# Prompt tiles of a two-layer hybrid encoder: probabilities times values as one float32 product

### What does this kernel compute?

```python
logits = jnp.einsum('bqgrd,bqkgd->bqgrk', qg, k_g).astype(jnp.float32) * ATTN_SCALE
logits = jnp.where(sel_ok[:, :, None, None, :], logits, NEG_INF)
probs = jax.nn.softmax(logits, axis=-1).astype(v_all.dtype)      # float32
out = jnp.einsum('bqgrk,bqkgd->bqgrd', probs, v_g)
```

### What was edited?

For the cores with prompt tiles, the values are kept in one float32 array, unscaled, in place of two float16 halves. The transposed probabilities are copied out of PSUM once, by ScalarE, as float32, and this copy frees the bank. VectorE has no low half to make, of either. The value product is one float32 matmul per 128 keys and head in place of three float16 ones. The core with the sampled stream is left as it was.

```diff
-        V16 = sb("V16", [P, -(-keys_n // P), 2, P], f16)
+        if sampled:
+            V16 = sb("V16", [P, -(-keys_n // P), 2, P], f16)
+        else:
+            V32 = sb("V32", [P, n_all, P])
...
+                                if sampled:
+                                    nc.scalar.activation(V16[:, value_at(u), 0], KVS[u % 3][:, P:2 * P], ACT.Copy, scale=V_SCALE).then_inc(S("vhi"), 1)
+                                else:
+                                    nc.scalar.activation(V32[:, value_at(u)], KVS[u % 3][:, P:2 * P], ACT.Copy).then_inc(S("vhi"), 1)
...
-                                dve.wait_ge(S("vhi"), u + 1)
-                                nc.vector.scalar_tensor_tensor(V16[:, gate_order[u], 1], KVS[u % 3][:, P:2 * P], V_SCALE, V16[:, gate_order[u], 0], ALU.mult, ALU.subtract)
...
-            PT, AT = [q.bitcast(f16) for q in Q5[0:3]], Q5[3]
+            PT, AT = [q.bitcast(f16) if sampled else q for q in Q5[0:3]], Q5[3]
...
-            MIXED = 0.5 * UNIT * H_SCALE / (P_SCALE * V_SCALE)
+            MIXED = 0.5 * UNIT * H_SCALE / (P_SCALE * V_SCALE if sampled else 1.0)
...
-                            nc.scalar.activation(hi, src, ACT.Copy, scale=P_SCALE).then_inc(S("phi"), 1)
+                            if sampled:
+                                nc.scalar.activation(hi, src, ACT.Copy, scale=P_SCALE).then_inc(S("phi"), 1)
+                            else:
+                                nc.scalar.activation(hi, src, ACT.Copy).then_inc(b.freed, 1)
...
-                        elif what[0] == "P":
+                        elif what[0] == "P" and sampled:
                             m, b, src, hi, lo = group_at(*what[1:])
                             dve.wait_ge(S("phi"), m + 1)
                             nc.vector.scalar_tensor_tensor(lo, src, P_SCALE, hi, ALU.mult, ALU.subtract).then_inc(b.freed, 1)
...
-                            for x, y in ((0, 0), (0, 1), (1, 0)):
+                            if not sampled:
+                                last = nc.tensor.matmul(o.ap[:, out], PT[m % 3][:, j * P:j * P + P], V32[:, kt, at],
+                                                        start=kt == 0, stop=(kt + 1) * P == length(t))
+                            for x, y in ((0, 0), (0, 1), (1, 0)) if sampled else ():
```

More of the change, by code:

```diff
@@ L559, in _ @@
                                 act.wait_ge(b.freed, b.n + 1)
-                                nc.scalar.activation(V16[:, value_at(u), 0], KVS[u % 3][:, P:2 * P], ACT.Copy, scale=V_SCALE).then_inc(S("vhi"), 1)
+                                if sampled:
+                                    nc.scalar.activation(V16[:, value_at(u), 0], KVS[u % 3][:, P:2 * P], ACT.Copy, scale=V_SCALE).then_inc(S("vhi"), 1)
+                                else:
+                                    nc.scalar.activation(V32[:, value_at(u)], KVS[u % 3][:, P:2 * P], ACT.Copy).then_inc(S("vhi"), 1)
                             if i > LAG:
@@ L662, in _ @@
                                 nc.vector.tensor_reduce(KSS[:, 2 * u:2 * u + 2], heads(KSQ, 2, HD), AX.X, ALU.add).then_inc(S("ksq"), 1)
-                                dve.wait_ge(S("vhi"), u + 1)
-                                nc.vector.scalar_tensor_tensor(V16[:, value_at(u), 1], KVS[u % 3][:, P:2 * P], V_SCALE, V16[:, value_at(u), 0], ALU.mult, ALU.subtract)
+                                if sampled:
+                                    dve.wait_ge(S("vhi"), u + 1)
+                                    nc.vector.scalar_tensor_tensor(V16[:, value_at(u), 1], KVS[u % 3][:, P:2 * P], V_SCALE, V16[:, value_at(u), 0], ALU.mult, ALU.subtract)
                             if i > LAG:
@@ L872, in _ @@
                                 act.wait_ge(b.freed, b.n + 1)
-                                nc.scalar.activation(V16[:, gate_order[u], 0], KVS[u % 3][:, P:2 * P], ACT.Copy, scale=V_SCALE).then_inc(S("vhi"), 1)
+                                nc.scalar.activation(V32[:, gate_order[u]], KVS[u % 3][:, P:2 * P], ACT.Copy).then_inc(S("vhi"), 1)
                             if s < n_all:
@@ L2169, in group_at @@
                     k, w = min(keys_in(t, kts[-1]), P), len(kts) * P
-                    return m, b, b.ap[0:k, 0:w], PT[m % 3][0:k, 0:w], PT[m % 3][0:k, 512:512 + w]
+                    return m, b, b.ap[0:k, 0:w], PT[m % 3][0:k, 0:w], PT[m % 3][0:k, 512:512 + w] if sampled else None
                 @block.scalar
```

### Where does the old version spend its time?

One profiled execution on the slowest core, in us unless ns is written; L12 is line 12 of the kernel. 1 busy time (PEld: TensorE's weight loads), 2 busy tenths in 40 slices (PEclk: granted clock), 3 DMA queues, 4 the chain that ended last, 5 costly groups with the idle time before them and its releaser, 6 DMA issues. The chain is left out here.

```text
span 1136.9 us, 16232 instructions; the slowest of 8 cores (34.7 to 1136.9 us)
## 1 busy us (share of the span) xinstructions
PE 970.0 (85%) x5808; PEld 536.4 (47%) x5808; DVE 768.2 (68%) x1543; ACT 504.7 (44%) x958; POOL 352.0 (31%) x516
## 2 busy tenths in 40 slices
PE   4779888998999999579998798888998679996775
PEld 3544433444555555346555555444554334544532
DVE  3857877777977878458776855234666469994822
ACT  4726746961333333266465654223335441111821
POOL 1830004523444543253223312013345004223421
PEclk9989998999999999879999999999999699997887
DMA  6521112521000200242233322045442232120520
GB/s 203 167 83 57 56 56 74 167 73 30 19 10 10 84 1 1 68 146 97 68 99 117 109 72 76 38 124 179 141 132 65 79 97 66 47 93 13 176 67 21
DMA packets 52389, 93.28 MB, mean 82 GB/s; under 512 B 8400, under 2 KB 18128, under 8 KB 52048
## 3 DMA queue, kind: packets, MB, share of 16 engines
q1 hardware_dynamic: 51888, 92.11, 25.6%
q10 hardware_dynamic: 416, 0.09, 0.0%
HBM read 74.88 MB, written 17.30 MB: 81 GB/s over the span
## 5 line engine op out<-in xcount | busy, mean ns | idle before, releaser
L373 PE MATMUL PS<-W,H 128*128 128x512 f16 (+1 forms) x2856 | 642.6, 382 | 30.9 <-DVE U L1768 10.6
L373 PEld LDWEIGHTS PS<-W,H 128*128 128x128 f16 x2856 | 280.3, 100 | 345.9 <-issue 27.3
L1335 DVE TENSOR_SCALAR_CACHE_REDUCE KIT<-SC,cand,rank 128x384 bf16<-128x384 f32 (+4 forms) x155 | 149.0, 961 | 3.5
L345 ACT ACTIVATE W<-U,cols 128x512 f16<-128x512 f32 (+1 forms) x168 | 114.4, 709 | 19.7 <-DMA U<-w_chunks 13.9
L2331 DVE SCALAR_TENSOR_TENSOR U<-PS,U 128x512 f16<-128x512 f32 (+3 forms) x112 | 63.3, 572 | 69.5 <-ACT U L2217 69.1
L352 DVE SCALAR_TENSOR_TENSOR W<-U,cols,W 128x512 f16<-128x512 f32 (+1 forms) x110 | 90.5, 843 | 16.2 <-ACT W L345 16.1
L359 POOL TENSOR_SCALAR U<-U,cols 128x512 f32<-128x512 f32 (+1 forms) x62 | 50.5, 814 | 137.2 <-ACT W L345 135.4
L2217 ACT ACTIVATE U<-PS 128x512 f16<-128x512 f32 (+3 forms) x112 | 55.7, 504 | 68.9 <-PE PS L2374 68.5
L361 POOL TENSOR_TENSOR W<-U,W 128x512 f16<-128x512 f32 x64 | 80.8, 1263 | 5.3
L1722 POOL TENSOR_TENSOR U<-U,cosT 128x1024 f32<-128x1024 f32 (+1 forms) x16 | 30.1, 1880 | 165.9 <-DVE U L1768 165.9
L1683 ACT ACTIVATE U<-PS 128x512 f32<-128x512 f32 x16 | 9.6, 597 | 159.2 <-PE PS L373 156.1
(11 more groups left out here) (189 smaller groups left out, 1215.2 us busy)
## 6 DMA issues: line engine op xcount, KB each, us to landing
U<-w_chunks SPq DMA_DIRECT2D x176, 256.0 KB, 3.3
U<-x_prompt SPq DMA_DIRECT2D x16, 512.0 KB, 4.7
p_spill<-U SPq DMA_DIRECT2D x8, 512.0 KB, 4.1
h_spill<-U SPq DMA_DIRECT2D x8, 512.0 KB, 2.8
U<-h_spill SPq DMA_DIRECT2D x8, 512.0 KB, 4.7
KIT<-p_spill SPq DMA_DIRECT2D x8, 512.0 KB, 5.5
U<-w_kvi SPq DMA_DIRECT2D x16, 164.0 KB, 4.3
q_spill<-U SPq DMA_DIRECT2D x9, 256.0 KB, 3.3
```

Of the source, the lines that this page charges most:

```text
L345: nc.scalar.activation(hi, stage, ACT.Copy, scale=gain).then_inc(S("whi"), 1)
L373: last = nc.tensor.matmul(b.ap[0:r, 0:w], H16[:, x, k, here], slot[:, y, k, 0:w], start=k == 0 and x + y == 0, stop=k == KT - 1 and x == 1)
L1335: nc.vector.tensor_scalar(MARKS[:, 0:length(t)], tile_scores(j), cand[:, j:j + 1].bitcast(f32), rank[:, j:j + 1], ALU.is_ge, ALU.add, accu ...
```

### How fast was the old version?

| | before |
|---|---|
| time, median of 3 runs | 1136.43 us (1130.52 to 1150.67) |
| profiled execution: its time | 1139.06 us |
| profiled execution: span of core 0 | 1136.9 us |
| spans of cores 1, 2, 4, 5, 6 | 1014.6, 779.1, 900.4, 919.3, 755.0 us |
| busy over the span: PE, DVE, ACT, POOL | 970.0, 768.2, 504.7, 352.0 us |
| value products L2390, 128x64 f16 | 1056, 52.6 us busy |
| low half of the probabilities L2331 | 112, 63.3 us busy |
| high half of the probabilities L2217 | 112, 55.7 us busy |
| transposes of the probabilities L2374, f32 | 352, 61.8 us busy |
| median weight load: f16 of L2390; f32 transpose of L2421; f32 product of L1872 | 98; 141; 192 ns |

### What did the forecast say?

TensorE was taken to limit layer 0's attention on core 0, with ScalarE and VectorE ahead of it in layer 1's; 7 - 6 - 1 - 3 = -3 us gave 1133 us, range 1118 to 1146.

### Did it help?

Slower: a run takes 1.0% more time than it did.

The kernel became 1% slower. It took 1144.37 us (median of 12 runs) against 1133.59 us before (median of 12 runs); the ratio is 1.0100, with a 95% interval of 1.0076 to 1.0125. Now and then a whole execution of either kernel is some per cent slower at a lower clock, and the ratios here leave such executions out. By the ratio the change cost about 11.3 us. The execution profiled after took 1142.36 us, its span on core 0 was 1140.2 us, and the other working cores ended at 1023.7 us or earlier.

What follows compares the result with a forecast made beforehand.

Steps and rivals of the forecast that it cites:

- +7 us on TensorE: Layer 0's attention: 288 key tiles, each 0.023 us dearer with the float32 product, 7 us more TensorE work on the path.
- -6 and -1 us back from VectorE in layer 0: Layer 0's attention: 6 us back from VectorE's backlog before the mixing, 1 us from the values' low halves.
- -3 us in layer 1: Layer 1's attention: sixteen low halves free 11 us of VectorE, but ScalarE and weight loads stay; 3 us back.
- Eight float32 products of 128 columns take 394.49 to 395.38, 0.111 us each: Timeline reading before the change, used to price the new float32 value product at 0.111 us a key tile.
- The 6 us for VectorE's backlog: Layer 0's attention: of TensorE's 9.8 us idle for the mixing of a tile, 6 us was to come back.
- The 1 us for the values' low halves: Layer 0: VectorE no longer making the values' low halves was to give back 1 us.
- The way to the other side that was named: Float32 load not hidden, 0.16 us a key tile: 352 tiles cost 25 us, about 1158 us; slower by over 2%: 0.05.

### Why was the prediction wrong?

The prediction was no change, 1133 us, as the sum of +7 us on TensorE, -6 and -1 us back from VectorE in layer 0, and -3 us in layer 1. The measured outcome is 1144.37 against 1133.59 us, ratio 1.0100 (1.0076 to 1.0125), so slower by 1%. The time lies inside the range that was given, 1118 to 1146 us, and that is luck: the price of the float32 product was far too small, and what came back was too small as well, so that the two misses cancelled in part.

**The step that failed: "Eight float32 products of 128 columns take 394.49 to 395.38, 0.111 us each".** They were four products. That stage, the retention, makes one product for each of its four heads, and a float32 product is two matmul instructions. A product of 128 by 128 with 128 columns therefore costs 0.223 us, not 0.111. With the change, 352 products stand in the trace as 704 instructions, and four key tiles take 0.84 us: 0.21 us a key tile against 0.0875 us for three half-precision products. Over the 288 key tiles of layer 0 that is 35.3 us more TensorE work by pace, where 7 us was forecast.

**The main cause of the outcome is this price.** With VectorE's low-half pass gone (the low half of the probabilities left out) and the half-precision products kept, the kernel took 1122.51 us, ratio 0.9872 (0.9809 to 0.9936) to before. The whole change has ratio 1.0100. The remaining step from the one to the other is the float32 product; the change also leaves out the low halves of the values, which that kernel kept. In layer 0's attention the step is 235.08 to 259.05 us, 24.0 us, and in layer 1's 41.16 to 44.65 us, 3.5 us. The relief of VectorE gives back 13.1 and 2.7 us of it. What is left is the growth of the two stages, 10.84 + 0.76 = 11.6 us, and the timed ratio says 11.3. The split depends on which side is changed first: with VectorE's pass in place, float32 products took layer 0's attention from 248.21 to 264.87 us, 16.7 us, in a profiled execution that was slower than the median. There was more idle time to hide them in: in that step TensorE's fell from 33.8 to 23.9 us.

**What sets the pace was judged rightly.** The prediction took the weight load, not the columns, to set it. With twice the columns (128 in place of 64, the results no longer those of the attention) the instructions start 0.112 us apart as they did, and the kernel has ratio 1.0107. With the stationary side halved to 64 columns, the load falls from 192 to 138 ns and the mean per instruction to 0.039 us; two of them start together and a pair follows every 0.058 us. The half-precision product has the same stationary size and a load of 98 ns, and twelve such instructions pass in 0.35 us. The Trainium skill, page "TensorE: Matmul & The Clock Gate", section "Weight-path perf modes — Fast Weight Load (FWL) and DoubleRow", says that the fast load is used for 128 weight columns of a type other than float32. By that rule the change gives up the fast load, and the loads of 98 and 192 ns agree.

**Why 35.3 us of work cost 24.0 us.** Against the kernel with half-precision products and no pass, TensorE's busy time in layer 0's attention rose by 30.3 us (208.41 to 238.69), and its idle time fell by 6.3 us (26.67 to 20.36). The idle time covers 6.3 of the 11.3 us between 35.3 and 24.0. The clock covers some more: the former spent 26.9 us of the stage at the lower clock level and the change 22.5 us, which at half speed is an estimate of 2 us. The remaining 3 us are not accounted for. After the first 30 us of the stage the mean clock was 1.00 with the change and 0.97 without. So the float32 products hide part of the waits and bring back a little of the clock. That this comes from the products, and not from the relieved VectorE, is borne out by the kernel with float32 products and VectorE's pass put back: its clock over most of the stage was 0.98, although its profiled execution, of 1168.2 us, was slower than its median of 1150.08 us.

**The relief of VectorE was undersized by half.** The 6 us for VectorE's backlog measured 13.1 us. The forecast counted only TensorE's wait for the mixing of a tile, which fell from 10.9 to 6.7 us. It left out the waits for the next tile's hidden state (3.0 us on the norm, gone) and 6.0 us of TensorE's busy time for the same instructions, most of it by the clock (36.7 us of the stage at the lower level before, 26.9 us without the pass). The relief depends on what TensorE does. With float32 products and the pass put back, that stage took 264.87 against 259.05 us, 5.8 us more in a profiled execution slower than its median, and the ratios to the kernel before, 1.0127 and 1.0100, differ by about 3 us with intervals that overlap. That a slower TensorE leaves VectorE the time to catch up is the likely reason; no run tested it by itself.

**In layer 1 the price was left out.** The 3 us that VectorE's relief was to give back there measured 2.7 us. But the forecast put the float32 products of the 64 key tiles there at nothing, since TensorE was the least busy of three engines, and they cost 3.5 us. So layer 1's attention grew by 0.76 us where 3 us less was forecast.

**The 1 us for the values' low halves is not shown.** In the profile of the change the attention began 1.1 us earlier than before (475.17 against 476.26 us). In the profiles with twice the columns and with half the stationary side, which leave out the same low halves, it began 2 us later (478.47 and 478.33 us).

**The way to the other side that was named** was the right kind, a dearer float32 product, with 0.16 us a key tile and 1158 us. The price per key tile was in fact higher, 0.21 us, and the time lower, since relief, hidden waits and clock gave back more than that case allowed.

### What carries over to other kernels?

Before a pace read from a timeline is multiplied, divide the count of records by the products that the code makes: a float32 product of this kernel is two instructions, each with its own load of the stationary side, while a float32 transpose is one. With 64 or 128 moving columns such a product is paid by that load: one float32 product (0.21 us) costs more than twice three half-precision ones (0.0875 us), and going from 64 to 128 columns is nearly free. When a change trades work between two engines, price its sides alone: here the relief of VectorE by itself was worth 1.3% (with the low half of the probabilities left out), and the product ate it and 1% more.

### What did the runs show of the hardware?

In layer 0's attention TensorE's granted clock went with how steadily the engine was fed. Around one change of tile, the kernel before reads (the window, then TensorE's two waits in it)

```profile
539.00:546.00 7.00, 4.16 (x39) 2.66 (x38) 5.91 (x12) 3.69 (x7) 2.16 (x2) 0.83 0.45 148
541.12 0.52 PE L2390 MATMUL PS<-V,U 128*128 128x64 f16 x12 [1.66 <-DVE U L2284]
542.83 0.63 PE L2421 MATMUL PS<-ident,U 128*128 128x128 f32 x4 [1.18 <-DVE H L392]
```

and the kernel with the change, at the same tile change, reads

```profile
545.50:552.50 7.00, 6.08 (x45) 4.76 (x45) 5.42 (x13) 4.19 (x9) 1.85 (x2) 1.00 0.41 131
547.54 1.10 PE L2398 MATMUL PS<-V,U 128*128 128x64 f32 x8 [0.60 <-DVE U L2292]
548.96 0.63 PE L2432 MATMUL PS<-ident,U 128*128 128x128 f32 x4 [0.31 <-DVE H L395]
```

Before, TensorE waited 1.66 and 1.18 us there and the granted clock averaged 0.83, a part of the stretch at the lower level of 1.2 GHz. After, the waits are 0.60 and 0.31 us and the clock stays at the full 2.4 GHz. With half-precision products and VectorE's pass gone the waits at this change of tile were 1.07 and 0.89 us, and there the clock still fell:

```profile
537.00:544.00 7.00, 5.04 (x40) 3.53 (x39) 4.14 (x9) 4.23 (x9) 1.87 (x2) 0.76 0.50 158
```

After the first 30 us of the stage the clock fell to the lower level five times before and three times with only the pass gone, besides a last fall 0.4 us before the stage ended. With the change it did not fall again in the stage. So a small part of the price in TensorE work came back as clock: a slower product had fewer idle stretches around it. More busy time alone does not do it. In layer 1's attention TensorE was busy 39.30 us with the change and 30.36 us before, and the clock averaged 0.78 and 0.81. All of these are single profiles.

The second surprise is that splitting one float32 product into two with half the stationary width each did not cost more. Sixteen instructions of 0.039 us took 0.62 us where eight of 0.105 us took 0.84 us, and layer 0's attention took 254.55 us against 259.05 us:

```profile
478.33:732.88 254.55, 233.75 (x2074) 140.50 (x2074) 127.44 (x302) 136.62 (x302) 68.21 (x79) 0.96 0.29 96
```

The instructions on the two halves of the output partitions start 7 ns apart, and such a pair follows every 0.058 us, where the full-width instructions follow every 0.112 us. Four key tiles save 0.22 us by it, but the four transposes ahead of them took 0.53 us to the next start in place of 0.44 us. What that switch consists of was not tested. The ratio to the kernel before was 1.0066 (1.0041 to 1.0091) against 1.0100 (1.0076 to 1.0125) for the change; the intervals overlap, so that the split is a gain is not shown by the times.
